# Two inverse transforms in plain fp32, and three modulation rows by quarters of the array, in an eight-core hybrid layer

## The chip, the cores and the metric

One Trainium2 chip. The kernel runs as one launch on eight cores that share nothing but HBM; each core computes 64 of the 512 latent tokens and writes its own piece of the output. The time is the device time in microseconds (us) of the slowest core.

## What is computed

The reference is one layer of a hybrid backbone: an adaLN-modulated RMSNorm, one input projection, three branches (latent attention, a diagonal state-space layer "S5", and a bidirectional order-2 Hyena long convolution by FFT), a gated merge, an output projection, a SwiGLU feed-forward part and a last RMSNorm. Everything is fp32. The two parts of it that the change touches:

```python
mx = (jax.nn.silu(c) @ ada_w[i] + ada_b[i]).reshape(bsz, N_MOD, 1, D_MODEL)   # six rows of 1024
...
def long_conv(u, h_fwd, h_bwd, bias):
    n = u.shape[1]
    n_fft = 2 * n
    spec_f = jnp.fft.rfft(h_fwd, n=n_fft, axis=0)
    spec_b = jnp.fft.rfft(h_bwd, n=n_fft, axis=0)
    y_f = jnp.fft.irfft(jnp.fft.rfft(u, n=n_fft, axis=1) * spec_f, n=n_fft, axis=1)[:, :n]
    y_b = jnp.fft.irfft(jnp.fft.rfft(u[:, ::-1], n=n_fft, axis=1) * spec_b, n=n_fft, axis=1)[:, :n][:, ::-1]
    return y_f + y_b + u * bias
...
for o, g in enumerate((g1, g2)):        # order 2: the second convolution takes the first one's output
    y = g * long_conv(y, filt[:, o, 0], filt[:, o, 1], bias[o])
...
x = x + mx[:, 2] * merge_branches(zx, (a_x, s_x, e_x), branches, w_out[i])
x = x + mx[:, 5] * swiglu(modulate(rmsnorm(x, norm_ffn[i]), mx[:, 3], mx[:, 4]), ffn_w_gu[i], ffn_w_down[i])
```

## The kernel before, in words

Each engine has its own hand-written instruction list; the engines meet at semaphores. The text falls into four phases with a barrier behind each, and then a tail.

**Fourth phase (about 363 us to 517 us): the Hyena convolutions.** `CONVS = [(0,0),(1,0),(0,1),(1,1)]` are four rounds `it` = 0 to 3 of (half of the channels, order). A DFT is a product with a table of cosines and sines. Every tensor is turned so that 256 channels are the moving columns. In a round TensorE (PE) makes the spectrum of the signal (`signal_spectra`, four frequency tiles `("Us", it, j)` in the PSUM banks 2, 3, 6, 7, with the filter taps of the next round, `taps(it+1, j)` in bank 5, between them), one modulation row (`ada`), the spectrum of the next round's filter (`filter_spectrum(it+1, j)`, `("G", it+1, j)`), and the inverse transform `("c", it, ...)`. VectorE (DVE) multiplies the two spectra for each tile j and signals `yt`; in the rounds of order 0 it writes the product to `tmp[j % 2]`, in those of order 1 to `yown[:, j]`.

Products in reduced precision are made exact enough by a split: a high part in fp32r (rounded) and a low part, and three matmuls, hi·hi, hi·lo and lo·hi (`mm3`, L558 to L560). The tables of the inverse are split into `iv_hi` and `iv_lo` in phase 3 by ScalarE (ACT, `table`). The product of a round of order 0 is split behind `yt`: ACT copies `y_hi` (L1166), GpSimd (POOL) subtracts `y_lo` (`low`, L2190) and signals `ytl`. PE waits for `ytl` of all four tiles before the inverse. DVE waits for `ytl` too: before it writes `tmp` for the tiles j = 2 and 3, before `next_signal` in round 1 (which uses `tmp`), and at the end of a round of order 0. Rounds of order 1 compute the inverse for the core's own 64 tokens alone, in plain fp32 (L1054).

`next_signal(half)` on DVE, in the rounds 1 and 2, turns the inverse of the round before into the signal of a round of order 1; PE's `signal_spectra` of the next round waits for its last part (`utl`).

**Modulation rows.** `own_product` (L565) multiplies `silx`, a vector that stands 64 times beside itself, with 1024 columns of `ada_w`: 16 matmuls of 512 columns, two at a time in the two 64-column halves of the array (`folded`). All 64 output rows of a half are equal. It gives the row already spread over 64 tokens, and DVE adds it to the bias (`ada_out`, tile `mxF`), which frees bank 5. Rounds 0, 1 and 2 compute one row each. In the profile a plain fp32 matmul shows as two instructions.

**Weights.** SyncE (SP) issues the weight loads, a "chunk" of up to 1 MB each, in one order that is computed in the program: each chunk has a slot of 8 KB per partition, a point at which the slot comes free, and a point at which PE uses it, and the loads are sorted by these. Loads of one queue go in order: a load that waits for its slot keeps back the ones behind it. 16 more slots (`late_slots`) open in the fourth phase where tables and buffers die: each names the step behind which it is free. ("Un", it) is the end of `signal_spectra(it)`, ("c", 1, 1) the end of the inverse of round 1, None waits for the last filter split (`hsl`), "late" for the barrier at the end of the phase. The 40 chunks of the feed-forward part, the output projection and the last branch use them.

**Tail (517 us to the end).** Branch product, output projection, norm, feed-forward up (`w_gu`, 24 chunks), down (`w_down`, 11 chunks), last norm, store.

## Time and profile before

| | us |
|---|---|
| median of 3 runs | 619.89 (617.96 to 620.19) |
| the profiled execution's own time | 616.94 |
| span of its slowest core (core 6) | 615.1 |
| spans of the eight cores, 0 to 7 | 614.4, 612.9, 606.9, 613.1, 608.4, 609.4, 615.1, 614.1 |
| busy on core 6: PE / DVE / ACT / POOL | 490.2 / 312.9 / 184.6 / 164.5 |
| DMA, core 6 | 113.96 MB, mean 185 GB/s |

The own time is the span plus 1.8 us around it. A row of a timeline or chain gives its start and its length from the start of the span; "waited" is what the engine sat idle before, and in the brackets stands what ended it. "PEclk" and "granted clock" are the share of TensorE's full clock that it was given; the lower of its two levels, 1.2 GHz, shows as 0.50. "DMA share" is the busy share of the core's 16 DMA engines.

### The profile page before, as it was taken

Reading aid. Unit: us, or ns where it says so; the run is one execution under the profiler, and the core shown is the slowest. Engines: PE = TensorE matmul, PEld = TensorE weight load, DVE = VectorE, ACT = ScalarE, POOL = GpSimd, SP = SyncE. Lnnn points to the kernel's source line nnn. Section 1 sums busy time; section 2 is a strip of 40 time slices with the busy share of each in tenths; the row PEclk is TensorE's granted clock in tenths of the full one; section 3 lists DMA queues with packets and bytes.
Section 4 is the critical chain, followed back from the end, with each engine's and each line's share of the span. In section 5 each row is a group of like instructions: output and inputs, shape, how many; then the busy total and the mean of one; then the engine's idle time right before and its main releaser. Section 6 shows DMA issues by size and latency. Waiting matters only on the chain.

```text
span 615.1 us, 7710 instructions; the slowest of 8 cores (606.9 to 615.1 us)
## 1 busy us (share of the span) xinstructions
PE 490.2 (80%) x2679; PEld 309.7 (50%) x2679; DVE 312.9 (51%) x610; ACT 184.6 (30%) x270; POOL 164.5 (27%) x225
## 2 busy tenths in 40 slices
PE   2661999977999779787777966869988976599994
PEld 1611888666577433546662542628666662233331
DVE  0698831264357254435989935476775873300102
ACT  3437212512254172426556121123131210110110
POOL 0009983000000387007478821132240200000000
PEclk9985999967999788797998977768998976988897
DMA  8999219310570227422269882619095499999992
GB/s 255 343 326 324 71 44 137 69 35 6 129 245 20 83 68 189 153 80 76 56 220 296 261 230 69 205 55 327 33 295 182 156 272 306 345 343 335 319 363 88
DMA packets 39298, 113.96 MB, mean 185 GB/s; under 512 B 2329, under 2 KB 13209, under 8 KB 35676
## 3 DMA queue, kind: packets, MB, share of 16 engines
q1 hardware_dynamic: 35168, 102.64, 52.6%
q10 hardware_dynamic: 4092, 10.83, 7.0%
q8 instruction: 21, 0.34, 0.2%
q14 instruction: 17, 0.14, 0.1%
HBM read 111.63 MB, written 0.26 MB: 182 GB/s over the span
## 4 chain that ended last, share of the span: by engine, by line
PE 51%; DVE 26%; DMA 9%; issue 6%; ACT 4%; SPq 2%; DVEq 1%; POOL 1%; ACTq 1%; POOLq 0%
PE PS L565 17%; PE PS L558 6%; PE PS L559 6%; PE PS L560 6%; DMA first_plain<-in_ada_w 5%; DMA plain<-in_ffn_w_down 3%; DVE tmp L1609 3%; DVE sz L1609 2%; DVE tw L1609 2%; DVE PS L1609 2%; PE PS L701 2%; PE PS L985 2%; SPq L2372 1%; DVE yown L1609 1%; PE PS L785 1%
## 5 line engine op out<-in xcount | busy, mean ns | idle before, releaser
L565 PE MATMUL PS<-late_plain,mT 128*64 128x512 f32 (+1 forms) x184 | 42.4, 625 | 0.9 <-ACTq L1557 0.8
L2190 POOL TENSOR_TENSOR y_lo<-tw,y_hi 128x1024 fp32r<-128x1024 f32 x8 | 19.0, 2377 | 89.0 <-ACT y_hi L1166 89.0
L558 PE MATMUL PS<-h_hi,whi 128*128 128x512 f32 x80 | 33.3, 416 | 6.6 <-DVE wlo L1612 6.6
L1612 DVE TENSOR_TENSOR wlo<-raw,whi 128x1024 fp32r<-128x1024 f32 (+1 forms) x14 | 17.3, 1237 | 35.5 <-ACT whi L1159 34.7
L565 PE MATMUL PS<-plain,silx 128*64 128x512 f32 x128 | 31.5, 649 | 1.0 <-issue 1.0
L559 PE MATMUL PS<-h_lo,whi 128*128 128x512 f32 x80 | 32.2, 402 | 0.0
L560 PE MATMUL PS<-h_hi,wlo 128*128 128x512 f32 x80 | 32.1, 401 | 0.0
L2261 POOL MEMSET cbd<- 128x2048 f32 x1 | 1.8, 1805 | 111.0 <-ACTq L1162 111.0
L565 PEld LDWEIGHTS PS<-late_plain,mT 128*64 128x64 f32 x184 | 13.9, 150 | 28.0 <-issue 26.5
L1609 DVE TENSOR_TENSOR tw<-PS,plain 128x512 f32<-128x512 f32 x16 | 11.1, 691 | 25.6 <-PE PS L988 24.5
L1609 DVE TENSOR_TENSOR gF<-PS,gF 128x512 f32<-128x512 f32 (+1 forms) x3 | 1.9, 647 | 43.4 <-PE PS L565 42.9
L1166 ACT ACTIVATE y_hi<-tw 128x1024 fp32r<-128x1024 f32 x8 | 8.5, 1057 | 51.9 <-DVEq L2038 51.9
L558 PE MATMUL PS<-whi,h_hi 128*128 128x512 f32 x32 | 13.4, 419 | 12.4 <-issue 12.4
L1159 ACT ACTIVATE whi<-raw 128x1024 fp32r<-128x1024 f32 (+1 forms) x14 | 14.2, 1014 | 29.7 <-DMA raw<-in_w_in 26.7
L601 PE MATMUL PS<-ones,sqc 128*128 128x1 f32 x56 | 12.3, 353 | 13.4 <-DVE sqc L1609 13.4
L558 PE MATMUL PS<-y_hi,fw_hi 128*128 128x256 f32 x64 | 20.4, 319 | 2.8 <-POOL y_lo L2190 2.8
L558 PE MATMUL PS<-u_hi,fw_hi 128*128 128x256 f32 x64 | 20.7, 323 | 2.3 <-DVE u_lo L1612 2.3
L565 PE MATMUL PS<-plain,ho 128*64 128x512 f32 x96 | 22.5, 622 | 0.0
L558 PEld LDWEIGHTS PS<-h_hi,whi 128*128 128x128 f32 x80 | 15.0, 188 | 11.0 <-DVE wlo L1612 7.4
L565 PEld LDWEIGHTS PS<-plain,silx 128*64 128x64 f32 x128 | 9.8, 148 | 20.0 <-issue 19.6
L560 PE MATMUL PS<-y_hi,fw_lo 128*128 128x256 f32 x64 | 19.7, 307 | 0.0
L559 PE MATMUL PS<-y_lo,fw_hi 128*128 128x256 f32 x64 | 19.6, 306 | 0.0
(391 smaller groups left out, 1256.7 us busy)
## 6 DMA issues: line engine op xcount, KB each, us to landing
plain<-in_ada_w SPq DMA_DIRECT2D x21, 1024.0 KB, 15.5
plain<-in_w_in SPq DMA_DIRECT2D x15, 1024.0 KB, 13.0
late_plain<-in_ffn_w_gu SPq DMA_DIRECT2D x13, 1024.0 KB, 24.9
late_plain<-in_ffn_w_down SPq DMA_DIRECT2D x8, 1024.0 KB, 24.1
raw<-in_w_in SPq DMA_DIRECT2D x12, 512.0 KB, 6.3
late_plain<-in_ffn_w_gu SPq DMA_DIRECT2D x6, 768.0 KB, 24.6
plain<-in_window SPq DMA_DIRECT2D x4, 1024.0 KB, 6.8
late_plain<-in_w_out SPq DMA_DIRECT2D x4, 1024.0 KB, 8.7
```

The source lines that it names most:

```text
L558: pe.matmul(o, w[0], x[0], start=first, stop=False)
L559: pe.matmul(o, w[0], x[1], start=False, stop=False)
L560: return pe.matmul(o, w[1], x[0], start=False, stop=last)
L565: ins = pe.matmul(PS[half(hf), 512 * b:512 * b + n], x, w[hf], start=first, stop=last)
L601: ins = pe.matmul(bank(0, 1, (KT + 1) * i + t), sqc[i % 2][:, 0, t0:t0 + P], ones[:, 0:1], start=True, stop=True)
L701: ins = pe.matmul(bank(b, 2 * NCH, 2 * NCH * j), uch2[:, 2 * i + j].rearrange("c s m -> c (s m)"), const("ORDER", NCH), start=True, stop=True)
L985: pe.matmul(bank(5, HC), x[:, f0:f0 + P], w[0], start=True, stop=(t > 0))
L1159: after().activation(whi[i][:, 0:kt * n], raw[i][:, 0:kt * n], ACT.Copy).then_inc(s_hi, 1)
L1166: return after().activation(o, i, ACT.Copy)
L1609: return after().tensor_tensor(o, x, y, op)
L1612: return after().tensor_tensor(o, x, hi_.bitcast(F32), ALU.subtract)
L2190: return pool.tensor_tensor(o, x, y, op)
```

## The change

1. The inverses of the rounds 0 and 1 take plain fp32 operands: the table `iv` is one unsplit tensor (its load is one of 1 MB in the place of two, and its two conversions on ACT are gone), and DVE writes the product to `yspec[:, j]`. 48 fp32r matmuls become 16 plain ones of 256 columns. They go by frequency tile: the first-sign matmuls of tile j wait for `yt` of tile j, and both output banks, 6 and 7, are opened ahead of the first. ACT's `y_hi` copy, POOL's `y_lo` and all `ytl` waits go.
2. `ada` becomes `ada_rows` and `ada_spread`. `ada_rows` multiplies `silc` (the vector with 32 columns) with 256 columns of the chunk in each quarter of the array, 32 matmuls, and leaves the row in four pieces in bank 5. ACT copies bank 5 (256 columns) to `arow`. Behind the second of the four filter spectra PE multiplies `arow` twice with a 0/1 table `ada_pick` (128x128) that brings each piece to 64 rows (`ada_spread`).
3. `yspec` lies at `R_TOP`, where `iv_lo` and a late slot were; `yown` at `R_OWN` goes. So the late slot at `R_TOP`, free behind ("c", 1, 1) before, is now one of the last three ("late"), and the slot at `R_OWN` takes its place in the order, free behind ("Un", 2).
4. A load of `ada_pick` (128 KB) is issued ahead of `own_raw` by ACT at the start of phase 4; ACT makes the filter copies of the next round behind the `arow` copy.

```diff
-        iv_hi = r("iv_hi", [P, 2, 4, HT], F32R)
+        iv = r("iv", [P, 2, 4, HT])
...
-        iv_lo = r("iv_lo", [P, 2, 4, HT], F32R)
+        yspec = r("yspec", [P, TT, 2 * HC])
...
-        yown = Region(R_OWN, R_OWN + 8 * K)("yown", [P, TT, 2 * HC])
...
         late_slots = [(R_U + 24 * K, ("Un", 0)), (R_SPLIT, None), (R_U - 8 * K, None), (kv_at, None), (R_U + 16 * K, ("c", 1, 1)),
-                      (R_TOP, ("c", 1, 1)), (R_OWN + 8 * K, ("Un", 2)), (att_at, ("Un", 2)), (att_at + 8 * K, ("Un", 3)),
+                      (R_OWN, ("Un", 2)), (R_OWN + 8 * K, ("Un", 2)), (att_at, ("Un", 2)), (att_at + 8 * K, ("Un", 3)),
                       (R_OWN + 16 * K, ("Un", 3)), (R_OWN + 24 * K, ("Un", 3)), (R_U, ("Un", 3)), (R_U + 8 * K, ("Un", 3)),
-                      (R_OWN, "late"), (R_OWN + 32 * K, "late"), (R_OWN + 40 * K, "late")]
+                      (R_TOP, "late"), (R_OWN + 32 * K, "late"), (R_OWN + 40 * K, "late")]
...
+            def ada_rows(v, b):
+                open_(b, ("row", v))
+                for k in range(KD):
+                    if k % 2 == 0:
+                        c, w = plain_chunk()
+                    for g in range(4):
+                        n = T // 2
+                        ins = pe.matmul(PS[32 * g:32 * g + 32, 512 * b:512 * b + n], silc[:, k, :],
+                                        w[:, k % 2, g * n:(g + 1) * n], start=(k == 0), stop=(k == KD - 1))
+                    if k % 2:
+                        close(ins, "own", ("plain", c))
+                ends["row", v] = ends["plain", c]
+
+            def ada_spread(v, b, count):
+                pe.wait_ge(s["row"], count)
+                open_(b, ("ada", v))
+                for i in range(2):
+                    ins = pe.matmul(bank(b, T // 2, i * (T // 2)), pick[:, i, :], arow[:, :], start=True, stop=True)
+                close(ins, "own", ("ada", v))
...
                 if it < 3:
-                    ada((0, 2, 3)[it], 5)
+                    ada_rows((0, 2, 3)[it], 5)
                 if it + 1 < len(CONVS):
                     for j in range(4):
                         filter_spectrum(it + 1, j)
+                        if j == 1:
+                            if it == 0:
+                                pe.wait_ge(ld["own"], 32)
+                            ada_spread((0, 2, 3)[it], 5, it + 1)
                 if o == 0:
-                    pe.wait_ge(s["ytl"], 4 * (it + 1))
                     if half_ == 0:
-                        pe.wait_ge(s["iv"], 2)
+                        pe.wait_ge(ld["part2"], 32)
                     for t in range(2):
-                        b = 6 + t
-                        open_(b, ("c", it, t))
-                        ts = slice(t * P, (t + 1) * P)
-                        for sign in range(2):
-                            for j in range(4):
-                                i = (j // 2 + sign) % 2
-                                ins = mm3(bank(b, HC, sign * HC), (iv_hi[:, i, j, ts], iv_lo[:, i, j, ts]),
-                                          tuple(y[:, j, i * HC:(i + 1) * HC] for y in (y_hi, y_lo)), j == 0, j == 3)
-                        close(ins, "hy", ("c", it, t))
+                        open_(6 + t, ("c", it, t))
+                    for sign in range(2):
+                        for j in range(4):
+                            if sign == 0:
+                                pe.wait_ge(s["yt"], 4 * it + j + 1)
+                            i = (j // 2 + sign) % 2
+                            for t in range(2):
+                                ins = pe.matmul(bank(6 + t, HC, sign * HC), iv[:, i, j, t * P:(t + 1) * P],
+                                                yspec[:, j, i * HC:(i + 1) * HC], start=(j == 0), stop=(j == 3))
...
-            table(iv_lo, iv_in[1], "iv", "part3")
...
-            table(iv_hi, iv_in[0], "iv", "part2")
...
             for it, (half_, o) in enumerate(CONVS):
-                y_hi = ybuf[it % 2][0]
-                for j in range(4):
-                    if it in (1, 2) and j == 0:
-                        taps_hi(it + 1, 0)
-                        taps_hi(it + 1, 1)
-                    if o == 0:
-                        act.wait_ge(s["yt"], 4 * it + j + 1)
-                        copy(y_hi[:, j, :], tmp[j % 2][:, :]).then_inc(s["yth"], 1)
...
+                    copy(arow[:, :], bank(5, T // 2)).then_inc(bank_free[5], 1)
+                    wait(act, taken["row", v])
+                    act.drain().then_inc(s["row"], 1)
...
-                    b, p = (2, 3, 6, 7)[j], yown[:, j, :] if o else tmp[j % 2]
+                    b, p = (2, 3, 6, 7)[j], yspec[:, j, :]
...
-                    if j >= 2 and o == 0:
-                        dve.wait_ge(s["ytl"], 4 * it + j - 1)
...
                 if it in (1, 2):
-                    dve.wait_ge(s["ytl"], 8)
                     next_signal(it - 1)
                 if it < 3:
                     ada_out((0, 2, 3)[it], 5)
-                if o == 0:
-                    dve.wait_ge(s["ytl"], 4 * (it + 1))
-                else:
+                if o:
...
-                for j in range(4 if it < 2 else 0):
-                    pool.wait_ge(s["yth"], 4 * it + j + 1)
-                    low(y_lo[:, j, :], tmp[j % 2][:, :], y_hi[:, j, :]).then_inc(s["ytl"], 1)
```

**DVE in round 1, from the last tile's product to the first step of `next_signal`** (`tmp` and `yspec` are the products, `parts` the inverse of round 0, a name in brackets is a semaphore waited for). Before:

```order
L1609 TENSOR_TENSOR tmp_57<-PS,Gs 128x512 [waits s_ytl,bank_free3,pe_hy]
L1609 TENSOR_TENSOR PS<-PS,Gs 128x512
L1609 TENSOR_TENSOR tmp_57<-tmp_57,PS 128x256 [waits bank_free7]
L1609 TENSOR_TENSOR tmp_57<-tmp_57,PS 128x256
L1609 TENSOR_TENSOR tmp_58<-parts_190 128x256 [waits s_qs,s_ytl]
```

Changed:

```order
L1633 TENSOR_TENSOR yspec<-PS,Gs 128x512 [waits bank_free3,pe_hy]
L1633 TENSOR_TENSOR PS<-PS,Gs 128x512
L1633 TENSOR_TENSOR yspec<-yspec,PS 128x256 [waits bank_free7]
L1633 TENSOR_TENSOR yspec<-yspec,PS 128x256
L1633 TENSOR_TENSOR tmp_58<-parts_188 128x256 [waits s_qs]
```

The same instructions in the same order; the waits for `s_ytl` are gone, and nothing else on DVE moves.

**PE at the inverse of round 1, changed** (the two rows ahead are the end of the filter spectrum, the last one the first tap of round 3):

```order
L560 MATMUL PS<-y_lo_182,fw_hi 128x256
L561 MATMUL PS<-y_hi_181,fw_lo 128x256
L1067 MATMUL PS<-yspec,iv 128x256 [waits s_yt,bank_free7,bank_free6]
L1067 MATMUL PS<-yspec,iv 128x256
L1067 MATMUL PS<-yspec,iv 128x256 [waits s_yt]
...
L1067 MATMUL PS<-yspec,iv 128x256 x9
L1007 MATMUL PS<-w_1_171,hidn 128x256 [waits bank_free5,in_w3_1,s_utl]
```

Before, its first matmul waited for `bank_free6` and `s_ytl`, and 24 of the 48 for bank 6 were issued ahead of bank 7's. Now the first waits for bank 7 as well, which DVE frees with its second instruction on tile 3.

**SP, the loads behind the inverse of round 1** (with the numbers of the tiles; `pe_hy` is the end of a step named in `late_slots`). Before:

```order
L2372 DMA late_plain4_206<-in_w_out 128x2x1024 [waits pe_hy]
L2372 DMA late_plain5_207<-in_ffn_w_gu 128x2048 [waits pe_hy]
L2372 DMA plain1_74<-in_w_branch_hy 128x2x1024 [waits s_hs]
L2372 DMA late_plain1_203<-in_w_out 128x2x1024 [waits s_hsl]
L2372 DMA late_plain2_204<-in_w_out 128x2x1024 [waits s_hsl]
L2372 DMA late_plain3_205<-in_w_out 128x2x1024 [waits s_hsl]
L2372 DMA late_plain6_208<-in_ffn_w_gu 128x2048 [waits pe_hy]
```

Changed:

```order
L2384 DMA late_plain4_205<-in_w_out 128x2x1024 [waits pe_hy]
L2384 DMA plain1_74<-in_w_branch_hy 128x2x1024 [waits s_hs]
L2384 DMA late_plain1_202<-in_w_out 128x2x1024 [waits s_hsl]
L2384 DMA late_plain2_203<-in_w_out 128x2x1024 [waits s_hsl]
L2384 DMA late_plain3_204<-in_w_out 128x2x1024 [waits s_hsl]
L2384 DMA late_plain5_206<-in_ffn_w_gu 128x2048 [waits pe_hy]
L2384 DMA late_plain6_207<-in_ffn_w_gu 128x2048 [waits pe_hy]
```

The first chunk of `w_gu`, 1 MB, went out with the last chunk of `w_out` behind the inverse of round 1; now it goes behind the three loads that wait for `s_hsl`. The other loads of the list keep their order.

## Rows read from the trace of the kernel before

**Rows 1.** The page's chain that ended last, core 6, shares of the span.
```profile
PE 51%; DVE 26%; DMA 9%; issue 6%; ACT 4%; SPq 2%; DVEq 1%; POOL 1%; ACTq 1%; POOLq 0%
```

**Rows 2.** Spans and granted clock of all cores: core, us, clock.
```profile
core 0: 614.4 us, clock 0.861
...
core 6: 615.1 us, clock 0.864
```

**Rows 3.** The chain in order of time, rounds 0 and 1: start, us, what.
```profile
421.66 1.29 POOL y_lo L2190
...
453.60 0.71 DVE PS L1609
...
454.89 0.43 DVE tmp L1609
455.40 0.64 ACT y_hi L1166
...
464.53 0.70 DVE mxF L1609
```

**Rows 4.** PE's timeline, rounds 0 and 1: start, us, engine, line, operation, waited.
```profile
406.68 9.55 PE L565 MATMUL PS<-plain,silx 128*64 128x512 f32 x32 [0.97 <-issue]
...
429.05 0.28 PE L560 MATMUL PS<-y_hi,iv_lo 128*128 128x256 f32 x1
...
440.89 7.18 PE L565 MATMUL PS<-plain,silx 128*64 128x512 f32 x32
...
463.23 0.28 PE L560 MATMUL PS<-y_hi,iv_lo 128*128 128x256 f32 x1
465.37 0.67 PE L985 MATMUL PS<-w,hidn 64*128 64x256 f32 x2 [1.85 <-DVE mxF L1609]
```

**Rows 5.** DVE's timeline, round 1, at two of its waits.
```profile
450.25 0.69 DVE L1609 TENSOR_TENSOR tmp<-PS,Gs 128x512 f32<-128x512 f32 x1 [0.44 <-PE PS L560]
...
457.55 0.93 DVE L1609 TENSOR_TENSOR tmp<-parts 128x256 f32<-128x256 f32 x2 [2.24 <-POOL y_lo L2190]
```

**Rows 6.** PE's timeline in earlier phases: the nearest matmuls to the new ones.
```profile
32.35 4.69 PE L617 MATMUL PS<-plain,silc 128*32 128x512 f32 x40
...
320.96 1.99 PE L916 MATMUL PS<-uTm,BT 128*128 128x256 f32 x8 [2.42 <-ACTq L1401]
```

**Rows 7.** Windows, core 6: engines' busy us; then clock, DMA share, GB/s.
```profile
404.00:412.00 8.00, 7.03 (x18) 2.60 (x19) 6.07 (x11) 1.06 (x1) 1.05 (x1) 0.52 0.01 1
...
417.00:426.00 9.00, 8.81 (x66) 8.60 (x65) 7.68 (x16) 4.02 (x6) 3.37 (x3) 0.81 0.97 288
...
466.00:470.00 4.00, 4.00 (x18) 3.14 (x16) 1.10 (x2) 0.00 (x0) 0.00 (x0) 0.57 1.04 296
```

**Rows 8.** SP's timeline on core 6: load issues behind round 1 and in round 2.
```profile
463.97 0.45 SPq L2372 DMA_DIRECT2D late_plain<-in_ffn_w_gu  x1
...
485.13 1.40 SPq L2372 DMA_DIRECT2D late_plain<-in_w_out  x3
```

**Rows 9.** Windows of DMA on core 6, rounds 2 and tail; columns as in rows 7.
```profile
470.00:480.00 10.00, 9.60 (x57) 7.08 (x58) 6.96 (x10) 1.06 (x1) 2.38 (x1) 1.00 0.20 67
...
488.00:504.00 16.00, 11.43 (x72) 10.06 (x72) 12.43 (x24) 3.81 (x7) 0.00 (x0) 0.72 0.98 306
...
520.00:600.00 80.00, 71.65 (x317) 24.83 (x316) 8.01 (x17) 10.12 (x18) 0.00 (x0) 0.89 0.99 342
```

**Rows 10.** The tail's last matmuls and the `w_out` issue, cores 6, 4 and 0.
```profile
604.81 1.94 PE L565 MATMUL PS<-plain,aT 128*64 128x512 f32 x8 [0.25 <-DMA plain<-in_ffn_w_down]
...
597.88 1.94 PE L565 MATMUL PS<-plain,aT 128*64 128x512 f32 x8 [0.19 <-DMA plain<-in_ffn_w_down]
477.83 1.39 SPq L2372 DMA_DIRECT2D late_plain<-in_w_out  x3
...
599.57 6.49 PE L565 MATMUL PS<-plain,aT 128*64 128x512 f32 x24
479.95 1.39 SPq L2372 DMA_DIRECT2D late_plain<-in_w_out  x3
```

51 lines of the change are left out of this document (29 added, 22 removed).

## The prediction

> **What bounds the kernel now.** The page's chain says who ends last over the whole span: PE 51%, DVE 26%, DMA 9% [rows 1]. Such shares mix stages, so I read next the chain in order of time through the fourth phase. In round 0 it runs from DVE's last product through ACT (`y_hi`) and POOL (`y_lo`, done at 422.95) into PE's inverse; in round 1 through ACT and POOL back into DVE, whose `next_signal` and `ada_out` end at 465.2 and release PE [rows 3]. PE's own timeline says the same from the other side: busy without a gap from 406.68 to the end of the inverse at 429.3 in round 0, idle for 1.85 before the first tap of round 2 at 465.37 in round 1 [rows 4]. So PE sets the end of round 0 and DVE that of round 1; rounds 2 and 3 are DVE's too, and the change takes no wait from DVE there. Behind the phase the DMA windows matter: the queues carry 67 GB/s in 470 to 480 and are full from 488 on, at 342 GB/s in 520 to 600 [rows 9]. The last rows of the tail tell who ends it. On core 6, the slowest, and on core 4, PE waited for the last chunk of `w_down` (0.25 and 0.19); on core 0, only 0.7 behind core 6 [rows 2], its last three chunks ran as one stretch of 24 instructions [rows 10].
>
> About 0.5%, 3.1 us, is what a measurement of this kernel tells from no change.
>
> **Round 0, PE's path.** The row product was 32 instructions (a plain fp32 matmul shows as two) in 9.55, and 7.18 in round 1 [rows 4]. It becomes 64 instructions of half the columns, four at a time. The nearest row is the same form with 512 columns, 40 in 4.69 [rows 6], 0.117 each: 64 of 256 columns are 3.75 at the full clock, as half of 7.18 would be. Until 412 the clock was 0.52 in the mean [rows 7], so 5.3 us pass at half clock and do three quarters of it: 6.2 in all, **3.35 less**. Bounds: 3.35 to 4.75 (if the clock rose earlier and only the ratio counted, 4.8 in all).
> The spread adds two 128x128 fp32 matmuls of 256 columns; four such took 1.99 [rows 6]: **+1.0**. The ACT copy ahead of it (256 columns; one of 512 took 0.64 [rows 3]) is hidden behind two of the four filter spectra, half of the 6.7 from 416.2 to 422.95.
> The inverse was 48 matmuls from 422.95, when `y_lo` was there, to 429.33, 6.4 [rows 3, 4]. Now it is 16. At 1.99/4 = 0.50 each that is 8.0; if the 0.2 to 0.3 that such a short stretch spends on filling and draining is taken off, 0.43 each, it is 6.9; at the clock of 0.81 that ruled 417 to 426 [rows 7] that is 8.5. I take 7.9: **+1.5**. PE comes to it at 406.68 + 6.2 + 6.7 + 1.0 = 420.6 and finds bank 7 and three tiles ready; the fourth is there by 421.0 (`y_lo` began at 421.66 behind a copy of 0.64), so it doesn't wait: of the 6.7 before, some **0.2** was a wait for `y_lo` and goes. Sum of round 0: 3.35 - 1.0 - 1.5 + 0.2 = **1.1 less**, bounds 0.3 and 3.4.
> The Trainium skill (FP8 and Floating Point Precision, "TensorE Precision Notes") says that a true fp32 product is four passes through the array. By that rule 16 plain matmuls stand for 64 passes against 48, the inverse would take 6.4 x 64/48 = 8.5, and round 0 would give 0.5 only, 0.6 less than taken. The row of 1.99 for four is a little below it.
>
> **Round 1, DVE's path.** The wait of 2.24 for `y_lo` ahead of `next_signal` [rows 5] goes; the usual gap of 0.09 stays: **2.15 less**. The gap of 0.44 ahead of tile 2 [rows 5] is where DVE waited for the first `y_lo` by the program, though the profile names PE; I count **0.35 less** of it (0 to 0.35). What is late next there? PE must end the inverse and have bank 5 free. The order shows that the inverse now waits for bank 7, which DVE frees with its second step on tile 3, 454.31 [rows 3]; so of "by frequency" little is left, as product and inverse overlap by one tile only. In the times of before, less the 0.35: start 453.96, end 461.9; DVE ends at 462.7. PE has 0.8 us to spare, and round 1 keeps its 2.5. The row product, shorter by 3.6, and the spread lie in PE's slack. Rounds 2 and 3: nothing from DVE's path, 0.
> Outside the phase: two table conversions on ACT and 1 MB of load go in phase 3, whose end is set by DVE and POOL; I take 0. The extra load that ACT issues at the start of phase 4 stands ahead of a gelu that PE needs only behind its first taps: 0.
> **The phase ends 1.1 + 2.5 = 3.6 earlier**; bounds 2.5 (0.3 + 2.15) and 5.9.
>
> **What comes back in the tail.** The first `w_gu` chunk was loaded at 463.97, ahead of the time in which the queues had room [rows 8, 9]. Now it goes behind the `w_out` loads (485.13), into the stretch where the queues are full: 1.05 MB at 342 GB/s [rows 9] are **3.1 us** that the end of the loads is later against the phase. Cores that wait for the last chunk pay all of it. I measure each core from its three `w_out` issues to the end of the down product [rows 8, 10]: core 6 485.13 to 606.75, 121.6; core 4 477.83 to 599.82, 122.0; both wait for DMA. Core 0 takes 479.95 to 606.06, 126.1, without such a wait. With 3.1 more the DMA way is 124.7 to 125.1. So a core like 6 gives back 3.1 and one like 0 nothing.
>
> **Sum.** On core 6: 3.6 - 3.1 = 0.5 less; on core 0: 3.6 less. The profiled execution (616.94) is 2.95 below the median of 619.89, so in the usual run the slowest core has a longer way than 121.6, and by how much is not shown. I take the middle of the two ends, 1.5 given back: 3.6 - 1.5 = 2.1 less, **617.8**.
>
> **Rivals.**
> *The tail is PE's.* If the slowest core is one like core 0, nothing comes back: 3.6 less, 616.3, and up to 5.9 less, 614.0, with the best prices of round 0. For it: the median lies above this execution, and core 0 is only 0.7 from the slowest. Against: core 6 itself.
> *Slower: the inverse meets the low clock.* After the idle time ahead of the first tap of round 2 the clock was 0.57 [rows 7]. PE will be idle for some 3 us ahead of the inverse of round 1 (it arrives earlier and waits for bank 7), and a plain fp32 matmul pays the clock in full. If half of the 16 ran at half clock, it would take 8 x 0.86 + 8 x 0.43 = 10.3, ending at 464.3, 1.4 behind the DVE time of 462.9 (462.7 and a start of 0.15). With round 0 at its worst (0.3) the phase is 0.3 + 2.5 - 1.4 = 1.4 shorter, the tail takes 3.1 back: 1.7 slower, 621.6. The point from which it decides: a phase shortened by less than 3.1 on a core that waits for the last chunk. Against it: before, 3 us of idle time ahead of this same inverse left it at the full clock.
> *It doesn't do what it says.* The spread stands in PE's order ahead of two filter spectra and the inverse; if the ACT copy came late (ACT does two tap copies ahead of it), PE would stand, and round 0 would give nothing: 2.5 less in the phase, of which the tail leaves between 0.6 more and 2.5 less; about 618.9.
>
> **How the numbers follow.** Part of the gain comes back, 0.5 to 3.1 less (617.8): 0.45. PE's tail (616.3): 0.33. Low clock (621.6): 0.14. The row comes late (618.9): 0.08. Range: 615.0, short of the best prices, to 621.2, which cuts the outer half of the slower case. Faster by over 3.1: all but a part of the second case, and a little of the first, 0.33. Slower by over 3.1 needs both low clock and worst prices: 0.08. Within: 0.59.
>
> **What would show it.** In the profile after: DVE's gap ahead of `next_signal` in round 1 at 0.1; the row product at 3.6 to 3.8 in rounds 1 and 2; the inverse at 6.9 to 8.5 for 32 instructions, starting in round 1 right behind DVE's second step on tile 3; the phase's end at about 513.5 on core 6 where it was 517. In the tail more cores should wait for the last chunk of `w_down`, and the way from the `w_out` issues to the end of the down product should be 124.7 to 125.1 on them. If no core waits there, or the queues have room between 488 and 600, the part that comes back is wrong. If PE, not DVE, releases the first tap of round 2, the price of the inverse is.

## The result, and the profile after

The changed kernel takes **0.9889 of the time before, interval [0.9851, 0.9928]**: some 6.9 us less, where the prediction had 2.1 less and a range that ended at 4.9 less (615.0 against 619.89). The medians of all executions are 617.36 us after and 620.04 before, four each; the ratio rests on 613.19 and 612.09 of the changed kernel, because in its other two executions, the profiled one (621.52, cores 2 and 3) among them, one die was disturbed. So what follows is read on the other six cores of the profiled execution, and of the two that the ratio rests on there is no trace.

Spans and clocks: core 0 and core 6 have the numbers that stand for before in [rows 2]; core 3 shows what the two cores left out look like.

```profile
core 0: 603.2 us, clock 0.881
core 3: 619.7 us, clock 0.869
core 6: 610.8 us, clock 0.872
```

PE's timeline on core 6 through rounds 0 and 1, which answers to [rows 4]:

```profile
404.35 5.68 PE L595 MATMUL PS<-plain,silc 128*32 128x256 f32 x64 [0.96 <-issue]
411.05 0.39 PE L559 MATMUL PS<-y_hi,fw_hi 128*128 128x256 f32 x1 [1.02 <-POOL y_lo L2209]
...
414.02 1.03 PE L605 MATMUL PS<-arow,pick 128*128 128x256 f32 x4
...
417.76 8.18 PE L1067 MATMUL PS<-yspec,iv 128*128 128x256 f32 x32
...
437.50 3.66 PE L595 MATMUL PS<-plain,silc 128*32 128x256 f32 x64
444.13 0.39 PE L559 MATMUL PS<-y_hi,fw_hi 128*128 128x256 f32 x1 [2.97 <-POOL y_lo L2209]
...
451.02 8.17 PE L1067 MATMUL PS<-yspec,iv 128*128 128x256 f32 x32
459.84 0.78 PE L1007 MATMUL PS<-w,hidn 64*128 64x256 f32 x2 [0.65 <-DVE mxF L1633]
```

The row product is 5.68 in round 0, where 6.2 was priced, and 3.66 in round 1, as priced. A new wait stands behind each of them: PE comes to the filter spectra before POOL has the low half of the filter signal, 1.02 in round 0 and 2.97 in round 1. The inverse is one stretch without a wait. The first taps of round 2 still wait for DVE, 0.65 where it was 1.85.

The same round 0 on core 0, where the stretch of the inverse had the full clock (its granted clock is 1.00 from 406 to 420, against 0.85 from 420 to 426 on core 6): the inverse takes 7.11, not 8.18.

```profile
399.90 5.29 PE L595 MATMUL PS<-plain,silc 128*32 128x256 f32 x64 [0.97 <-issue]
406.59 0.39 PE L559 MATMUL PS<-y_hi,fw_hi 128*128 128x256 f32 x1 [1.40 <-POOL y_lo L2209]
...
413.28 7.11 PE L1067 MATMUL PS<-yspec,iv 128*128 128x256 f32 x32
```

Round 1 is not the same on every core. On cores 5 and 7 the pause of 2.98 behind the shorter row product was followed by filter spectra at half clock (0.50 from 444 to 447 on core 5), and PE comes to the next taps without any wait for DVE:

```profile
444.00:447.00 3.00, 2.62 (x12) 2.62 (x13) 2.23 (x4) 0.00 (x0) 0.33 (x1) 0.50 0.98 330
...
461.50 0.70 PE L1007 MATMUL PS<-w,hidn 64*128 64x256 f32 x2
```

DVE's timeline on core 6 in round 1, which answers to [rows 5]. The gap ahead of `next_signal` is gone (451.94 to 452.03, before 2.24). The gap of 0.44 ahead of tile 2 is still there. The inverse starts at 451.02, 0.11 behind the end of DVE's second step on tile 3:

```profile
446.87 0.69 DVE L1633 TENSOR_TENSOR yspec<-PS,Gs 128x512 f32<-128x512 f32 x1 [0.44 <-issue]
...
450.21 0.70 DVE L1633 TENSOR_TENSOR PS<-PS,Gs 128x512 f32<-128x512 f32 x1
451.02 0.92 DVE L1633 TENSOR_TENSOR yspec<-yspec,PS 128x256 f32<-128x256 f32 x2
452.03 0.92 DVE L1633 TENSOR_TENSOR tmp<-parts 128x256 f32<-128x256 f32 x2
```

Windows on core 6, columns as in [rows 7]. Behind the first taps of round 2 (from 459.84) the clock is 0.93 from 460 to 462 and full from 462 to 466, where 466 to 470 had 0.57 before; the DMA queues are nearly as full in the tail as they were [rows 9]:

```profile
420.00:426.00 6.00, 6.00 (x25) 4.88 (x24) 3.31 (x7) 0.41 (x1) 0.00 (x0) 0.85 1.00 377
...
462.00:466.00 4.00, 4.00 (x27) 3.35 (x26) 2.36 (x5) 0.00 (x0) 0.00 (x0) 1.00 0.37 148
...
520.00:600.00 80.00, 74.25 (x317) 25.30 (x315) 5.94 (x14) 8.77 (x17) 0.00 (x0) 0.87 0.96 328
```

SP on core 6 issues the last three `w_out` loads at 478.22 and all `w_gu` chunks behind them, none ahead, as the change has it [rows 8]. The tail's last matmuls, cores 1, 4 and 6, answer to [rows 10]: cores 1 and 4 wait for a chunk of `w_down`, for 0.18 and 0.43, and core 6, which did wait before, runs the last three chunks as one stretch.

```profile
478.22 1.39 SPq L2384 DMA_DIRECT2D late_plain<-in_w_out  x3
479.65 3.09 SPq L2384 DMA_DIRECT2D late_plain<-in_ffn_w_gu  x3
```

```profile
599.23 2.28 PE L566 MATMUL PS<-plain,aT 128*64 128x512 f32 x8 [0.18 <-DMA plain<-in_ffn_w_down]
...
596.26 1.94 PE L566 MATMUL PS<-plain,aT 128*64 128x512 f32 x8 [0.43 <-DMA plain<-in_ffn_w_down]
...
596.73 5.67 PE L566 MATMUL PS<-plain,aT 128*64 128x512 f32 x24
```

I cut phase 4 into stretches at PE's milestones and take the mean over cores: eight cores before, six after. A stretch is named by what starts and ends it. Here taps are named by the round whose filter they make, so "the taps of round 3" are those that PE makes first in round 2, and each is timed at its second pair of matmuls (`w,hid`). In bold are the only two in which PE's code differs ahead of a first tap; row product 2, shorter too, lies in the last stretch of the phase.

| us | before | after | difference |
|---|---|---|---|
| first taps of round 0 to those of round 1 | 23.65 | 23.25 | -0.40 |
| to row product 0 (the filter spectra of round 0) | 17.10 | 15.30 | -1.80 |
| **to the taps of round 2 (row product, spectra, inverse of round 0)** | 23.38 | 21.51 | **-1.87** |
| to row product 1 | 11.31 | 11.24 | -0.07 |
| **to the taps of round 3 (the same of round 1)** | 25.08 | 23.36 | **-1.72** |
| to row product 2 | 11.66 | 11.25 | -0.41 |
| to branch 2 (with row product 2) | 38.23 | 37.74 | -0.49 |
| phase 4 in all | 150.40 | 143.63 | -6.77 |
| branch 2 to the end of down (tail) | 91.65 | 91.78 | +0.13 |

So the two stretches that I had priced at 1.1 + 2.5 = 3.6 gave 1.9 + 1.7 = 3.6. Two things are off. The other stretches of the phase gave another 3.2; most of it is in the filter spectra of round 0, where core 6 had a clock of 0.50 from 388 to 394 before. And the tail, from which I had 1.5 given back, is level to 0.1. Both needed an experiment.

The table is not yet the 6.9. In the changed kernel's profiled execution phase 4 starts 2.9 later than before (364.2 against 361.4, means over the cores of the table; single cores from 361.6 to 369.2), so that the mean span is only 3.7 us shorter (608.1 against 611.8).

### The profile page after: what moved, and what is told of

Its sections match the earlier page's. It is cut to its first block, busy times and chain, and to the rows that moved or that the text cites. A ratio compares the mean times of both kernels' runs of the same rounds, so it can differ in the third digit from the quotient of the medians.

```text
span 619.7 us, 7839 instructions; the slowest of 8 cores (603.2 to 619.7 us)
## 1 busy us (share of the span) xinstructions
PE 485.9 (78%) x2755; PEld 312.1 (50%) x2755; DVE 314.6 (51%) x610; ACT 176.7 (29%) x263; POOL 154.1 (25%) x217
## 4 chain that ended last, share of the span: by engine, by line
PE 43%; DVE 28%; DMA 11%; issue 6%; ACT 6%; SPq 2%; ACTq 2%; DVEq 1%; POOL 1%; POOLq 0%
PE PS L566 12%; DMA first_plain<-in_ada_w 5%; PE PS L559 5%; PE PS L560 4%; PE PS L561 4%; DMA plain<-in_ffn_w_down 3%; DVE yspec L1633 3%; DVE PS L1633 2%; DVE tmp L1633 2%; DMA uch<-us 2%; DVE tw L1633 2%; DVE sz L1633 2%; SPq L2384 2%; PE PS L1007 2%; DVE sd L1633 2%
## 5 line engine op out<-in xcount | busy, mean ns | idle before, releaser
L1633 DVE TENSOR_TENSOR tw<-PS,plain 128x512 f32<-128x512 f32 x16 | 11.1, 691 | 24.7 <-PE PS L1010 23.6
L566 PE MATMUL PS<-plain,ho 128*64 128x512 f32 x96 | 22.8, 630 | 0.0
L559 PEld LDWEIGHTS PS<-h_hi,whi 128*128 128x128 f32 x80 | 15.6, 195 | 11.2 <-DVE wlo L1636 7.4
L1506 ACT ACTIVATE Gs<-PS,cst 128x512 f32<-128x512 f32 x16 | 11.0, 688 | 31.5 <-PE PS L561 28.3
L559 PEld LDWEIGHTS PS<-y_hi,fw_hi 128*128 128x128 f32 x64 | 13.3, 207 | 13.0 <-POOL y_lo L2209 11.6
L1633 DVE TENSOR_TENSOR tmp<-PS,mxF 128x512 f32<-128x512 f32 x2 | 1.4, 692 | 35.4 <-PE PS L566 35.4
```

What stands on the lines that cost most here:

```text
L559: pe.matmul(o, w[0], x[0], start=first, stop=False)
L566: ins = pe.matmul(PS[half(hf), 512 * b:512 * b + n], x, w[hf], start=first, stop=last)
L1506: ins = after().activation(Gs[:, j, :], bank(filter_bank(it, j)), ACT.Identity, scale=cst[:, col:col + 1])
L1633: return after().tensor_tensor(o, x, y, op)
```

## The experiments

Three batches ran, each on another chip, and each with its own executions of the kernel before. I name the theories as the expectations do. **A**: half of the gain is from the clock in phase 4, because phase 3 ends otherwise. **B**: the parts were priced too low and simply add up. **C**: the tail gives nothing back. Behind the first batch came **P**: the tail gives 3 us back on a core whose tail waits for DMA, and nothing on one whose tail is PE's.

In the tables, "core span" is the mean span of all core executions with a mean granted clock of at least 0.89, with its 95% uncertainty, each core execution counted as one of its own. It picks cores by their clock: it says what a change is worth to such a core, not what it does to the device time. The ratio is that of the slowest core, with its interval.

| kernel | core span at 0.89 and more | ratio |
|---|---|---|
| batch 1, before | 607.7 +- 0.4 | |
| again | 605.1 +- 1.0 | 1.0004 [0.9962, 1.0046] |
| inv_only | 607.4 +- 1.0 | 1.0027 [0.9984, 1.0071] |
| rows_only | 608.5 +- 1.0 | 1.0052 [1.0018, 1.0086] |
| slot_later | 610.8 +- 0.8 | 1.0034 [1.0003, 1.0066] |
| batch 2, before | 605.7 +- 0.4 | |
| base | 605.5 +- 0.7 | 0.9969 [0.9912, 1.0026] |
| again2 | 602.6 +- 0.9 | 0.9984 [0.9941, 1.0027] |
| by_tile | 604.5 +- 0.9 | 1.0000 [0.9961, 1.0039] |
| slot_kept | 600.6 +- 1.0 | 0.9912 [0.9869, 0.9955] |

In batch 3 hardly a core had that clock, so there the span is the mean over the core executions at 0.83 to 0.86:

| kernel | core span at 0.83 to 0.86 | ratio |
|---|---|---|
| batch 3, before | 616.1 +- 0.8 | |
| base2 | 616.7 +- 1.1 | 0.9971 [0.9935, 1.0008] |
| again3 | 611.5 +- 0.6 | 0.9912 [0.9881, 0.9943] |
| slot_kept2 | 611.9 +- 0.6 | 0.9898 [0.9863, 0.9933] |

### The changed kernel again

No edit.

> The changed kernel once more, against the kernel before on the same chip. Its first comparison gave 0.989, some 6.9 us less, where the prediction had 2.1 less. If that holds, the ratio is 0.985 to 0.993 again; if it was the placing of a few runs, it is 0.995 to 1.0. On undisturbed cores the two filter spectra of round 0 (tile groups before the first row product) take 15.0 to 15.6 us again where the kernel before has 16.8 to 17.7.

Measured: 1.0004, no difference, and filter spectra of 15.1 to 17.7 on the six cores outside the pair 4 and 5, which had a lower clock. The ratio is at the edge of the expectation's second case (the placing of a few runs), and the spectra miss theirs on two of the six cores. The same program that gave 0.989 gave 1.000 on this chip, while its core spans fell by 2.6. The experiments on the tail, below, bear on what differs between the two comparisons.

### One part alone: the row product

The kernel before with this, the ACT copy, the `pick` table and the buffers of both; the inverse stays:

```diff
-                    ada((0, 2, 3)[it], 5)
+                    ada_rows((0, 2, 3)[it], 5)
 ...
                         filter_spectrum(it + 1, j)
+                        if j == 1:
+                            ada_spread((0, 2, 3)[it], 5, it + 1)
```

> The kernel before with only the row product of the change (a quarter of the columns in each quarter of the array, then the spread); inverse and the table conversion of phase 3 stay as before. Theory A (about half the gain comes from work that the diff does not touch, because phase 3 ends otherwise and TensorE's half-clock stretches fall elsewhere in phase 4): round 0's filter spectra stay at 16.8 to 17.7 us, each of the three row products is 2 to 3.4 us shorter, half of it is eaten where the inverse waits, and the ratio is 0.995 to 1.0. Theory B (the parts were priced too low and simply add up): the row products alone give 3 to 4 us, ratio 0.993 to 0.995, with nothing changed elsewhere.

Measured: slower, 1.0052. The stretch of round 0 takes 24.3 on five of the six cores outside the pair 0 and 1 (22.8 in base and in slot_later, whose compute is that of before), that of round 1 takes 25.0 as before. PE's timeline on core 5 in round 0, and the same of base (the kernel before, in batch 2) on core 2; under each, the window of the inverse:

```profile
397.57 5.37 PE L596 MATMUL PS<-plain,silc 128*32 128x256 f32 x64 [0.97 <-issue]
404.26 0.39 PE L561 MATMUL PS<-y_hi,fw_hi 128*128 128x256 f32 x1 [1.31 <-POOL y_lo L2226]
...
413.88 0.39 PE L561 MATMUL PS<-y_hi,iv_hi 128*128 128x256 f32 x1 [2.77 <-POOL y_lo L2226]
```

```profile
413.90:421.80 7.90, 7.90 (x50) 7.74 (x51) 2.68 (x6) 0.98 (x3) 0.00 (x0) 0.78 0.96 313
```

```profile
398.18 9.57 PE L565 MATMUL PS<-plain,silx 128*64 128x512 f32 x32 [0.97 <-issue]
...
414.51 0.39 PE L558 MATMUL PS<-y_hi,iv_hi 128*128 128x256 f32 x1 [0.82 <-POOL y_lo L2190]
```

```profile
414.50:421.00 6.50, 6.49 (x51) 6.30 (x52) 2.70 (x6) 1.05 (x3) 0.00 (x0) 1.00 0.97 330
```

The row product is 4.2 shorter, and all of it goes into waits (1.31 ahead of the filter spectra and 2.77 ahead of the inverse, where base has 0.82) and into the spread. From the start of the row product to that of the inverse it is 16.3 here on all eight cores, and 16.3 on seven of base's eight. So with the inverse of before, round 0 is set by the chain DVE, ACT, POOL, not by PE. The longer pause then costs something: behind it the clock falls for part of the inverse, 0.78 against 1.00, and the inverse takes 7.5 instead of 6.0 from its first matmul to its last. That is the mechanism of my second rival (the inverse meets the low clock), in a kernel that lacks the other half of the change. Both theories are wrong here; neither saw a loss.

### The other part alone: the inverse

The changed kernel with the row product of before (the two edits above taken back, and the ACT copy):

> The changed kernel with the row product of before: what is left is the plain fp32 inverse by frequency and the table conversion taken out of phase 3. Theory A: round 0's filter spectra fall to 15.0 to 15.6 us as in the changed kernel, round 0's row product takes about 1 us less than before because more of it has full clock, and the ratio is 0.992 to 0.995, more than half of the gain without the row product. Theory B: the filter spectra stay at 16.8 to 17.7, the inverse saves 1 to 2 us in round 1 and loses 1 to 1.5 in round 0, ratio 0.998 to 1.0.

Measured: round 1's stretch is 22.84, as in the full change (22.81 to 22.85 on eleven of the twelve cores of again and again2 outside the slower pair; before 25.0), so **all** of round 1's gain is the inverse's. Round 0's is 21.7 to 23.1, mean 22.45, against 22.81: almost nothing. Core 1 in both rounds:

```profile
399.47 8.77 PE L566 MATMUL PS<-plain,silx 128*64 128x512 f32 x32 [0.97 <-issue]
...
414.02 7.07 PE L1063 MATMUL PS<-yspec,iv 128*128 128x256 f32 x32
...
446.16 7.14 PE L1063 MATMUL PS<-yspec,iv 128*128 128x256 f32 x32 [0.46 <-issue]
454.98 0.67 PE L1007 MATMUL PS<-w,hidn 64*128 64x256 f32 x2 [1.67 <-DVE mxF L1622]
```

In round 0 PE comes to the inverse late, with all products ready. Theory A's sign, filter spectra at 15.0 to 15.6, is seen on seven of eight cores here, but slot_later, which has the phase 3 of before, shows 15.0 to 16.8 as well, and again has up to 17.7. So phase 3 doesn't decide it, and A falls in this form. B falls too: the parts don't add. In round 0 the row product alone gives -1.2 (slower), the inverse alone 0.4, both together 1.84.

### The full change, round 0

With both, on core 2 of again2 (in again the stretch takes 20.96 to 21.06 on six cores):

```profile
397.85 6.10 PE L595 MATMUL PS<-plain,silc 128*32 128x256 f32 x64 [0.97 <-issue]
404.55 0.39 PE L559 MATMUL PS<-y_hi,fw_hi 128*128 128x256 f32 x1 [0.60 <-POOL y_lo L2209]
...
407.52 1.03 PE L605 MATMUL PS<-arow,pick 128*128 128x256 f32 x4
...
411.26 7.10 PE L1067 MATMUL PS<-yspec,iv 128*128 128x256 f32 x32
```

Against base on core 2 the inverse starts 2.92 earlier behind the start of the row product (13.41 against 16.33) and ends 1.84 earlier (20.97 against 22.81 to the next taps), so it costs 1.08 more itself. From its first matmul to its last it takes 7.10 where the three-product form takes 6.01. It starts at 411.26, while DVE is still at its last product, whose last step ends at 411.97.

### The inverse by tile instead of by frequency

```diff
+                    pe.wait_ge(s["yt"], 4 * it + 4)
                     for t in range(2):
                         open_(6 + t, ("c", it, t))
-                    for sign in range(2):
-                        for j in range(4):
-                            if sign == 0:
-                                pe.wait_ge(s["yt"], 4 * it + j + 1)
-                            i = (j // 2 + sign) % 2
-                            for t in range(2):
+                        for sign in range(2):
+                            for j in range(4):
+                                i = (j // 2 + sign) % 2
```

> The changed kernel with its plain fp32 inverse by output tile (it waits for all four products, then does one output tile after the other) instead of by frequency. The same 32 matmuls. If the order by frequency matters because it starts ahead of VectorE's last product, rounds 0 and 1 are each 1 to 2.5 us longer than in again2 and the ratio goes up by 0.002 to 0.004; if VectorE has finished all four products before TensorE comes to the inverse, the two orders are the same within 0.3 us in both rounds.

Measured: round 0 21.83 against 20.97, 0.86 more; round 1 22.84 against 22.95, nothing (means of six cores each). In round 0 the inverse starts at 412.23, right behind DVE's last step, and has to wait:

```profile
412.23 7.15 PE L1065 MATMUL PS<-yspec,iv 128*128 128x256 f32 x32 [0.65 <-issue]
```

Neither case of the expectation came (1 to 2.5 in both rounds, or under 0.3 in both), and the ratio tells no difference (1.0000 against 0.9984). So the order by frequency is worth 0.9 us to PE, all in round 0. In round 1 the first taps behind it wait for DVE in any case.

### The tail: the first late chunk later, and early again

slot_later is the kernel before with one release point changed: no compute moves, only the first `w_gu` chunk behind round 1 goes to where the change puts it, behind the `w_out` loads.

```diff
-                      (R_TOP, ("c", 1, 1)), (R_OWN + 8 * K, ("Un", 2)),
+                      (R_TOP, ("Un", 2)), (R_OWN + 8 * K, ("Un", 2)),
```

The expectation describes the two release points in other words; the edit is this: the end of `signal_spectra(2)` in place of the end of the inverse of round 1.

> The kernel before with one edit: the first late chunk of w_gu waits for the third pass of round 0's inverse normalisation instead of the first store of the late inverse, so it and the five behind it start later on SP's queue, and no compute changes. The prediction took it that such a delay comes back at the tail, where w_out is waited for on five of eight cores: then the phase-4 end stays and the time rises by as much as the chunk is late, 0.5 to 3 us, ratio 1.001 to 1.005. Theory C (the tail gives nothing back, because the ring of late chunks has room): ratio 1.000 within 0.001, and the way from the issue of w_out to the end of down gets shorter by the delay.

slot_kept is the changed kernel with the buffer of its products in rounds 2 and 3 put back to where it was, so that the first late chunk keeps the time that it had before:

```diff
+        yown = Region(R_OWN, R_OWN + 8 * K)("yown", [P, TT, 2 * HC])
 ...
-                      (R_OWN, ("Un", 2)), (R_OWN + 8 * K, ("Un", 2)),
+                      (R_TOP, ("c", 1, 1)), (R_OWN + 8 * K, ("Un", 2)),
 ...
-                      (R_TOP, "late"), (R_OWN + 32 * K, "late"),
+                      (R_OWN, "late"), (R_OWN + 32 * K, "late"),
 ...
-                                            yspec[:, j, x * HC:(x + 1) * HC], start=(j == 0), stop=(j == 3))
+                                            yown[:, j, x * HC:(x + 1) * HC], start=(j == 0), stop=(j == 3))
 ...
-                    b, p = (2, 3, 6, 7)[j], yspec[:, j, :]
+                    b, p = (2, 3, 6, 7)[j], (yown if o else yspec)[:, j, :]
```

> The changed kernel with one thing put back: in the last two rounds the product of the spectra is written to its own buffer as before, so the first late chunk of w_gu is released by the end of round 1's late inverse again, not by the end of round 2's signal spectra. No instruction of TensorE, VectorE or ScalarE moves. Theory P: the 3 us that the tail gives back stay saved, the core spans at a mean clock of 0.89 and more are 4.5 to 5.5 us below base, and the ratio is 0.990 to 0.996. Rival (the tail gives nothing back): the same as again2 within 1 us. A gain over 4 us in phase 4 itself would be against both.

SP's issues of slot_later on core 2 (none of `w_gu` ahead of 480) and of slot_kept on core 0 (one at 452.06):

```profile
480.08 1.40 SPq L2372 DMA_DIRECT2D late_plain<-in_w_out  x3
481.52 2.14 SPq L2372 DMA_DIRECT2D late_plain<-in_ffn_w_gu  x3
```

```profile
452.06 0.45 SPq L2385 DMA_DIRECT2D late_plain<-in_ffn_w_gu  x1
...
471.50 1.39 SPq L2385 DMA_DIRECT2D late_plain<-in_w_out  x3
```

Measured: slot_later costs 610.8 - 607.7 = **3.1 us** (+- 0.9) on cores at 0.89 and more, in line with the 1.05 MB at 342 GB/s of the prediction; by the slowest core it costs 1.0034. slot_kept gains 605.7 - 600.6 = **5.1 us**, 2.0 more than again2; and its phase 4 is no shorter than that of again2 (143.3 against 142.0 in the mean of cores outside pair 4 and 5, or 6 and 7), so the 2.0 are the tail's. On cores that wait for DMA there, the way from the `w_out` issues to the end of down is 121.3 in base (8 cores), 123.6 in again2 (6) and 125.9 in again (6), and 120.6 in slot_kept (8). Theory C falls for such cores: the give-back is real. On cores at 0.83 to 0.86 slot_later costs nothing that can be told (619.2 +- 1.6 against 618.2 +- 1.2).

But not every core is of that kind. Windows in the middle of the tail of again2, core 1 and then core 2; then, on the chip of batch 3, base2 (the kernel before), core 4, and again3 (the changed kernel), core 1:

```profile
540.00:560.00 20.00, 20.00 (x104) 7.02 (x100) 0.00 (x0) 1.69 (x3) 0.00 (x0) 1.00 0.99 342
```

```profile
540.00:560.00 20.00, 20.00 (x86) 6.62 (x84) 0.00 (x0) 0.00 (x0) 0.00 (x0) 0.81 1.00 335
```

```profile
560.00:580.00 20.00, 20.00 (x87) 6.87 (x84) 1.38 (x2) 1.68 (x3) 0.00 (x0) 0.81 0.99 331
```

```profile
560.00:580.00 20.00, 18.93 (x83) 6.89 (x81) 1.94 (x3) 4.78 (x8) 0.00 (x0) 0.81 1.00 329
```

At a clock of 1.00 PE does 104 instructions in 20 us and gets ahead of the loads; at 0.81 it does 86, and the loads are ahead of it. The waits say the same, again2 on core 1 and then again3 on core 1 (engine, tile, source: us in total, times, longest); core 2 of again2 has none for DMA at all:

```profile
PEld PS L566 <- DMA late_plain<-in_ffn_w_down: 5.7, 4, 2.8
PEld PS L566 <- DMA plain<-in_ffn_w_down: 5.3, 3, 1.9
```

```profile
PEld PS L566 <- DMA plain<-in_ffn_w_down: 0.4, 1, 0.4
```

### The third chip: cores at 0.81

> The kernel before, unchanged, so that its trace, its core spans and the scatter of its time stand beside the others of this batch. Expected: ratio 1.000 within 0.003; phase 4 (first taps to branch 2) 146 to 149 us on cores at full clock, as in slot_later; where the granted clock of the tail is 0.96 PE waits for DMA there in total 10 to 30 us, and where a pair of cores is held at 0.80 it waits for none.

> The changed kernel a third time. Theory P (the change is worth 2 to 3 us to a core whose tail waits for DMA, since 3 of the 5 us saved in phase 4 come back there, and up to 5 us to a core whose tail is PE's; the first comparison was one of cores at a tail clock of 0.83 to 0.88, where no core waited): core spans at a mean clock of 0.89 and more are 2 to 3 us below those of base, the ratio of the slowest cores is 0.993 to 1.001. Rival (the 6.9 us of the first comparison are the change's own and the 0.0 us of the second a disturbance): ratio 0.986 to 0.992.

base has the waits in the tail that I expected, at their low end (8 to 20 us by core, 10 to 30 expected). base and again2 did as theory P has it on cores at 0.89 and more (602.6 against 605.5); the ratio of the slowest cores came out 0.9984, inside the 0.993 to 1.001 of P and outside the rival's. The cores at 0.83 to 0.86 gained less than the 4 to 5 that P has for them: 3.5 in batch 2 (614.5 +- 1.1 against 618.0 +- 0.7) and 2.5 in batch 1 (615.7 +- 0.5 against 618.2 +- 1.2). To see P's other side, cores whose tail is PE's, I ran a third batch, whose chip I couldn't choose:

> The kernel before again, in a third batch, to give core spans and a trace beside the next two, above all if this batch's cores have another granted clock. Expected: ratio 1.000 within 0.003.

> The changed kernel a fourth time. Theory P as before: by core, 2.5 to 3.2 us less where the tail waits for DMA and 4 to 5.5 us less where it does not; slowest core 0.990 to 1.000, nearer 0.990 only if nearly all cores run their tail at a clock of 0.83 to 0.88 as in the first comparison. Rival (0.989 is the change's own ratio): 0.986 to 0.992 whatever the clocks.

> The version with the early release of the first late chunk a second time. Core spans at a mean clock of 0.89 and more 4.5 to 5.5 us below base2, slowest core 0.988 to 0.995 of the kernel before, and 1.5 to 2.5 us below again3 in the core spans.

Its chip happened to be the case that P speaks of: no core of base2 waits for DMA in the tail, the clock of the tail is 0.75 to 0.83. The tail, from branch 2 to the end of down, takes 94.3 in base2 and 94.7 in again3 on the same six cores (without 2 and 3, which have another clock), while it grew by 2.7 from base (89.8, eight cores) to the cores of again2 that wait for DMA (92.6, six cores). One core of base2 and then of again3:

```profile
core 1: 618.8 us, clock 0.823
```

```profile
core 1: 610.3 us, clock 0.845
```

again3 is 0.9912 [0.9881, 0.9943], 4.6 us less by core span (611.5 against 616.1), and slot_kept2 is no better by core span (611.9) although its chunk is loaded early: with PE's tail the load's time is worth nothing. The same kernel, then, is 0.991 here and 1.000 or 0.998 on the chips of batches 1 and 2. P had the two kinds of tail right. One thing it had not: six of base2's eight cores are held at 0.81 (as I call a granted clock that stays at this level for tens of us) in phase 4 as well (row product 1 takes 8.63 there, not 7.1), and no core of again3 or slot_kept2 is. The two cores of base2 that are not held have a phase 4 of 148.7 in the mean, all eight 149.2, so this is 0.5 of the gain in phase 4; whether the change keeps the low clock away or the executions just fell so, no run tells. slot_kept2 was against my expectation (it should have been 1.5 to 2.5 below again3; of cores at 0.89 and more it had only four, 598.8 +- 5.0, too few to say anything).

The rule of the Trainium skill that bears on this is on its page "TensorE: Matmul & The Clock Gate", section "Part 1: The HAM clock gate (the "warmup" mystery)": a peak-current limit holds the clock of a whole die at 13/16, 0.81, under load. The level agrees with the rows of 0.81 above. The extent doesn't: in again2 core 1 has 1.00 in the same stretch, and core 2 of the same die 0.81. The measurement decides: here some cores of a die are held and others are not.

## Why the prediction was wrong, step by step

**The range was 615.0 to 621.2, the ratio of the first comparison gives 613.** Two terms of the sum failed: the stretches of phase 4 outside the two priced ones were taken at nothing and gave 3.2, and the tail was to give 1.5 back and gave back nothing that shows. In the order of the steps:

1. *Round 0, 1.1 less (0.3 to 3.4)*: measured 1.87 in the first comparison, 1.84 in batch 2 (base against again2, six cores each). The size came near, the path was wrong. The prediction has PE set the end of round 0. But in the kernel before it is 16.3 from the start of the row product to that of the inverse on all eight cores of the profiled execution, whether the row product takes 9.0 or 10.0, and PE waits 0 to 1.2 for `y_lo` at its end; rows_only shows the same 16.3 with a row product of 5.4. The chain DVE, ACT, POOL sets it, with PE close behind, and the 3.35 of the row product alone is worth nothing. It counts because the other half of the change takes this chain away; then PE's new wait for the filter signal's `y_lo` (0.6 to 1.4) sets the start of the inverse, at 13.4 on every core outside the held pairs. The prediction had this wait at nothing and the old one at 0.2; the two nearly cancel. Of the prices, the row product was right (6.2 taken; its own terms, 3.75 with 5.3 us at 0.52, make 6.3; 5.68 on core 6 and 6.10 on core 2 of again2). The inverse was taken at 7.9; it is 7.1 at the full clock and 8.2 on core 6. The Trainium skill (FP8 and Floating Point Precision, "TensorE Precision Notes") has four passes for a true fp32 product. An estimate by that rule, 64 passes for the 48 that took 6.0 at the full clock, is 8.0. The trace has 7.10 for 16, 0.44 each, which is 3.5 times the 0.125 of one of the 48, not 4. The row of 1.99 with filling taken off (6.9) came nearer.
2. *Round 1, 2.5 less*: measured 1.72 as a mean of the first comparison, 2.03 on core 6, 2.3 in batch 2. The 2.15 of the wait for `y_lo` came (rows of DVE above, inv_only); the further 0.35 ahead of tile 2 didn't, the gap of 0.44 is still there. That it ends with DVE was right on four of the six cores (0.65 of waiting for `mxF` on core 6). That the row product adds nothing in round 1 was not right everywhere: on cores 5 and 7 the longer pause is followed by half clock, PE ends the round, and the stretch takes 24.3 instead of 22.8 to 23.0. inv_only, without the shorter row product, has 22.8 on all eight cores.
3. *Rounds 2 and 3, 0*: the other stretches gave 3.2 us in the first comparison, 0.40, 1.80, 0.07, 0.41 and 0.49. The sum had no term for the clock there. But little of this is the change's. In batch 2 the same stretches give 1.1 (0.3 between the first taps of rounds 0 and 1, 0.15 in the spectra of round 0, 0.7 from row product 2 on), and the two that lead to row products 1 and 2 are 11.1 in both kernels. In batch 3 these two are also 11.1 in both, on the cores of base2 that are not held. The 1.8 in the spectra of round 0 lies within the scatter of the clock from core to core and from execution to execution: the kernel before has 15.6 to 17.7 there, mean 17.1, and the same program in base has 15.0 to 16.9, mean 15.9; the changed kernel has 15.0 to 17.7 in again2, mean 15.7. Why the clock falls on one core and not on the next is open.
4. *Outside the phase, 0*: in batch 1 phase 4's first taps start at 361.4 in slot_later and rows_only, which have the phase 3 of before, and at 361.2 in again and inv_only, means of eight cores. In batch 2 it is 362.4 in base and 360.0 to 361.6 in the three others, with single cores from 357 to 367. Nothing stands out of that scatter, nor do the 2.9 by which the first comparison's profile starts later.
5. *The tail gives back 1.5, the middle of 0 and 3.1*: the price of 3.1 was right (slot_later, 3.1 +- 0.9), and so was who pays it. The step that failed is which cores set the time. I took the profiled execution's core 6, which waited 0.25 for its last chunk, for one of two equal cases. It was the end of one case: the tail's clock in that execution was 0.83 to 0.88 and no core's waits for DMA there (PE's and its weight loads' added) came to more than 3 us, where base on the chip of batch 2 has a clock of 0.91 to 0.96 there and waits of 8 to 20. A wait of 0.25 says that DMA and PE are level, and anything that makes PE slower takes DMA out of it. The rival "the tail is PE's" (616.3) fits the first comparison in kind; in batches 1 and 2 most cores were of the other kind.
6. *The slower rival*: its mechanism exists. In rows_only the inverse has 0.78 after a pause of 2.77, 1.5 us longer. In the full change the pause lies ahead of the filter spectra, and on cores 5 and 7 it cost 1.4 there. The argument against the rival (3 us of idle time left the inverse of round 1 at the full clock) was read on core 6 alone: in the same execution that inverse takes 6.0 on cores 4 to 6 and 7.7 to 8.6 on the other five.

Added up, the stretches of the first comparison's profile are 3.6 as priced, 3.2 elsewhere in phase 4 and nothing back in the tail: 6.6 of the 6.9. That the sum comes so near is in part luck, as 1.8 of it is scatter and the ratio rests on two executions without a trace. What repeats, on cores that are not held, is 1.8 and 2.2 us in rounds 0 and 1, and the 3 us that a tail waiting for DMA takes back. The forecast of 2.1 less is a ratio of 0.9966, which the intervals of again and again2 hold and that of again3 does not.

In batches 1 and 2 the core spans fell by 2.6 and 3.1, but the slowest core of an execution did not. It is most often one with a mean clock below 0.89, and on a core that is held at 0.81 in phase 4 (0.81 from 420 to 460 on core 6 of again2) the change is worth less. There the plain inverse takes 8.57 where the three-product form took 6.7, and round 0 keeps nearly nothing of its gain: 23.4 on all six held cores of again, again2 and slot_kept, 23.6 to 23.7 on nine of the ten of slot_later, base and base2 (the tenth has 24.5). The inverse of round 0 on core 6 of again2, a held core and the slowest of its execution:

```profile
415.15 8.57 PE L1067 MATMUL PS<-yspec,iv 128*128 128x256 f32 x32
```

Phase 4 is then 3.0 us shorter in all (150.1 on the held pair of base, 147.2 on that of again2), where it is 5.3 shorter on the other cores, and the tail of this pair is 2.0 longer. One thing stays open besides: the changed kernel has more core executions below a mean clock of 0.89 (47 of 96 and 44 of 96, against 89 of 280 and 93 of 280 before). inv_only and slot_later have 34 of 96 each, rows_only 53, slot_kept 49 of 104. Whether faster work pulls the limit in more often, or the order of the executions did, no run here tells apart.

**The version to keep is slot_kept**: 0.9912 [0.9869, 0.9955] in batch 2 and 0.9898 [0.9863, 0.9933] in batch 3. The change as it stands is level with before in batch 2 (0.9984) and level with slot_kept in batch 3 (0.9912).

## What to carry to other kernels

When the time from one start to another is the same on every core, whatever PE's own product between them takes, PE does not set it: look for that before you price PE's part. Before you split a price between two cases (PE's tail or DMA's), look at how near they are: a wait of 0.2 us for the last chunk says that both end together, and the clock of the day decides. A part of a change can be a loss alone and a gain with the other part, so run each alone before you keep or drop it. When a buffer moves, look at which load its old place released, and put the load back first.

## What the runs showed of the hardware

- In the tail some cores, mostly two neighbours, are held at a clock of 0.81 for tens of us, and do 86 instructions where the others do 104; the cores beside them keep 1.00. On the third chip nearly all cores are.
- A pause of 2.8 us of PE ahead of 50 matmuls was followed by a mean clock of 0.78 in them; with one of 0.8 it was 1.00. A pause alone does not decide it: in the kernel before, behind pauses of 2.8 to 3.2 ahead of the inverse of round 1, it took 6.0 on three cores and 7.7 to 8.6 on five.
- A plain fp32 matmul of 128x128 with 256 columns took 0.44 us at the full clock in a stretch of 16 (7.07 to 7.15 for 16), and 0.54 on cores held at 0.81 (8.57). The 48 fp32r matmuls that it replaces took 6.0 and 6.7.
- The same two programs differed by 1.1% in one comparison, by 0.9% in another and by nothing in two more; the last three were on three chips.
